# A state-space block's convolution moved ahead of its rotations and scan, with table loads reordered and a second sine table

**Profile.** One profiled execution on the slowest core, in us unless ns is written; L12 is line 12 of the kernel. 1 busy time (PEld: TensorE's weight loads), 2 busy tenths in 40 slices (PEclk: granted clock), 3 DMA queues, 4 the chain that ended last, 5 costly groups with the idle time before them and its releaser, 6 DMA issues.

```text
span 1384.7 us, 28725 instructions
## 1 busy us (share of the span) xinstructions
PE 1331.2 (96%) x10596; PEld 1212.7 (88%) x10596; DVE 946.9 (68%) x1477; ACT 578.1 (42%) x1278; POOL 550.5 (40%) x622
## 2 busy tenths in 40 slices
PE   6999899989999999999899999999999999999997
PEld 4799899988977888887899999999999997887675
DVE  6526786865368877787796766556666558676388
ACT  6523343346476766244633333333333326443120
POOL 4887868682033334132234234434234331000041
PEclk9899999999999999999999999999999999999999
DMA  9422344345356653522314543545534459995894
GB/s 343 134 83 70 107 110 116 108 113 148 95 171 203 200 192 139 163 91 77 92 48 154 193 136 126 181 138 185 187 130 134 162 182 388 372 312 213 286 324 172
DMA packets 184404, 234.60 MB, mean 169 GB/s; under 512 B 17708, under 2 KB 118640, under 8 KB 184304
## 3 DMA queue, kind: packets, MB, share of 16 engines
q1 hardware_dynamic: 180128, 221.36, 49.1%
q10 hardware_dynamic: 4176, 11.89, 2.2%
HBM read 170.29 MB, written 61.73 MB: 168 GB/s over the span
## 4 chain that ended last, share of the span: by engine, by line
PE 56%; DVE 10%; issue 3%; ACT 3%; DMA 2%; POOL 1%; POOLq 0%; ACTq 0%; SPq 0%; DVEq 0%
PE bank L2533 30%; PE bank L2447 11%; PE bank L308 3%; PE bank L1803 2%; PE bank L2464 1%; PE bank L1840 1%; ACT hp L1909 1%; PE bank L1180 1%; DVE Lc L1632 1%; PE bank L1195 1%; DVE stat L1942 1%; DVE xt L1979 1%; DVE split L2576 1%; PE bank L1237 1%; PE bank L1226 1%
## 5 line engine op out<-in xcount | busy, mean ns | idle before, releaser
L2447 PE MATMUL bank<-split 128*128 128x512 f32 x924 | 212.4, 390 | 3.7 <-DVE split L2580 3.3
L2447 PEld LDWEIGHTS bank<-split 128*128 128x128 f32 x924 | 172.7, 188 | 45.5 <-DVE split L2576 6.8
L2533 PE MATMUL bank<-Tlo,rh 128*128 128x272 f32 x640 | 184.7, 289 | 0.0
L2533 PE MATMUL bank<-Thi,rh 128*128 128x272 f32 x640 | 184.2, 288 | 0.0
L2533 PE MATMUL bank<-Thi,rl 128*128 128x272 f32 x640 | 184.0, 288 | 0.0
L308 PE MATMUL bank<-hT_hi,whi 128*128 128x384 f32 (+1 forms) x504 | 167.8, 333 | 3.8 <-DVE wlo L298 3.6
L308 PE MATMUL bank<-hT_lo,whi 128*128 128x384 f32 (+1 forms) x504 | 165.8, 329 | 0.0
L308 PE MATMUL bank<-hT_hi,wlo 128*128 128x384 f32 (+1 forms) x504 | 165.7, 329 | 0.0
L2533 PE MATMUL bank<-hT_lo,rh 128*128 128x272 f32 x480 | 138.5, 289 | 0.0
L2533 PE MATMUL bank<-hT_hi,rl 128*128 128x272 f32 x480 | 138.4, 288 | 0.0
L2533 PE MATMUL bank<-hT_hi,rh 128*128 128x272 f32 x480 | 137.9, 287 | 0.0
(11 more groups left out here) (463 smaller groups left out, 3246.7 us busy)
## 6 DMA issues: line engine op xcount, KB each, us to landing
wada<-w_ada SPq DMA_DIRECT2D x12, 2048.0 KB, 11.0
raw<-w_up SPq DMA_DIRECT2D x40, 512.0 KB, 5.1
wsum<-w_down SPq DMA_DIRECT2D x11, 1024.0 KB, 5.6
wt<-wsum SPq DMA_DIRECT2D x11, 1024.0 KB, 4.0
rW<-wt SPq DMA_DIRECT2D x44, 256.0 KB, 6.4
split<-split SPq DMA_DIRECT2D x22, 512.0 KB, 4.9
wraw<-w_in SPq DMA_DIRECT2D x21, 512.0 KB, 4.1
rows<-convrow ACTq DMA_DIRECT2D x16, 577.5 KB, 3.7
```

Source lines behind the costliest of these rows:

```text
L2447: last = pe.matmul(ps[down_bank(q, r)][:], a[:, rows], w, start=(k == 0 and m == 0), stop=(k == KH - 1 and m == 2))
L2533: last = pe.matmul(ps[banks[c]][:, 0:NC], w[:, ks], a, start=(n < 3 and k == 0 and p == 0), stop=(k == 3 and p == 2), skip_group_check=True)
```

**Starting point.**

| | before |
|---|---|
| median of 3 runs | 1387.47 us (1384.96 to 1394.6) |
| the profiled execution | 1386.77 us, span 1384.7 us |
| PE busy | 1331.2 us (96%) |
| DVE busy | 946.9 us (68%) |
| ACT busy | 578.1 us (42%) |
| POOL busy | 550.5 us (40%) |

**Computes.**

```python
h = layer_norm(x) * (1 + sc1) + sh1
u, q, k, v, z, b_raw, a_raw = jnp.split(h @ w_in, SPLITS, axis=-1)
# S5: per group a complex diagonal state of 64, x = f * (B u), then
#   state[l] = ab * state[l-1] + x[l];  y = Re(C state) + D u;  y = gelu(y), GLU
# gated DeltaNet: q, k, v go through
def causal_conv(x, buf, w):
    xp = jnp.concatenate([buf.astype(x.dtype), x], axis=1)
    y = sum(xp[:, j:j + L] * w[j] for j in range(CONV_WIDTH))   # width 4, then silu
    return y, xp[:, -(CONV_WIDTH - 1):]
```

**Change tried.** On VectorE the first three batches do a block's convolution first and then, in block 1, all three rounds of rotations and the scan (before: two rounds ahead of the convolution of block 1, the third round and the scan ahead of that of block 2). On SyncE the `Mt` loads of the batch before go behind the weight load of block 1 instead of that of block 0, and the wait for the cleared tables moves to just before them. The last batch writes its sines to a tile of its own, so GpSimd waits for one rotation fewer; and its Z comes between the second and the third chunk of its block 1.

```diff
-        (bas,), _ = seq(endA, ("bas", [8, TILES * P]))
+        (bas, phS_last), _ = seq(endA, ("bas", [8, TILES * P]), ("phS_last", [P, GB, W5]))
+        ends = lambda b: isinstance(b, int) and b == NB5 - 1
...
             def taps_table(b):
 
+                sp.wait_ge(on["cleared"], 5)
                 sp.wait_ge(on["k_evac"], count(b * 2 + 2))
...
                     sp.dma_start(wraw[:, n % 2, :].rearrange("p (k n) -> p k n", k=KD), win[:, :, bass.ds(b * P + (j + 1) * 512, P)]).then_inc(on["raw"][n % 2], 16)
+                    if n == 0 and not (isinstance(b, int) and b == 0):
+                        s5_constants(b)
+                    if n == 1 and not (isinstance(b, int) and b == 0):
+                        taps_table(b - 1)
...
-                    if n == 0 and not (isinstance(b, int) and b == 0):
-                        s5_constants(b)
-                        taps_table(b - 1)
...
             batch(0)
-            sp.wait_ge(on["cleared"], 5)
...
+            sin = phS_last if ends(b) else phS
+
             def phases():
-                pool.wait_ge(on["s5_rot"], alone(pool, count(b * 2)))
+                pool.wait_ge(on["s5_rot"], alone(pool, count(b * 2 - (1 if ends(b) else 0))))
 
                 g(pool.tensor_copy(phC[:, :, 0:HEAD], preC[:, gs, :]))
-                g(pool.tensor_copy(phS[:, :, 0:HEAD], preS[:, gs, :]))
-                grow(g, phC, phS, GB, HEAD - 1, NCH)
+                g(pool.tensor_copy(sin[:, :, 0:HEAD], preS[:, gs, :]))
+                grow(g, phC, sin, GB, HEAD - 1, NCH)
...
-        def in_block(e, slot, n):
-
-            def bank_free(c):
-                e.wait_ge(on["in_evac"], count(n * 3 + (c - 2)))
-            proj_block(e, slot, n + 1, (0, 1, 2), bank_free, hT_hi, hT_lo)
+        def in_block(e, slot, n, parts=(0, 1, 2)):
+
+            def bank_free(i):
+                e.wait_ge(on["in_evac"], count(n * 3 + (parts[i] - 2)))
+            proj_block(e, slot, n + 1, parts, bank_free, hT_hi, hT_lo, chunks=[CH[c] for c in parts])
...
-            turned(dve, cG[:, gsl, :], z, phS[:, gsl, :], 1).then_inc(on["z_read"], 1)
+            turned(dve, cG[:, gsl, :], z, (phS_last if ends(b) else phS)[:, gsl, :], 1).then_inc(on["z_read"], 1)
...
-            with pool.Fori(1, NB5) as b:
+            with pool.Fori(1, NB5 - 1) as b:
                 s5_batch_tables(pool, b, n0, 28, trigs)
+            s5_batch_tables(pool, NB5 - 1, n0, 28, trigs)
...
+                    if n == 1 and last:
+                        in_block(pe, n % 2, b * 4 + (NU + n), (0, 1))
+                        s5_Z(pe, b)
+                        in_block(pe, n % 2, b * 4 + (NU + n), (2,))
+                        s5_K(pe, b)
+                        continue
...
-                    if at == 1:
+                    if at == 1 and final:
                         s5_scan_first(dve, b)
-                    if at == (1 if final else 2):
                         s5_scan(dve, b)
...
                         split_lo(dve, sl, n + 3)
+                    if at == 1 and not final:
+                        s5_scan_first(dve, b)
+                        s5_scan(dve, b)
```

More of the change, by code:

```diff
@@ L574, in outputs @@
                 pool.wait_ge(on["ca_ready"], alone(pool, count(b + 1)))
+            sin = phS_last if ends(b) else phS
             def phases():
-                pool.wait_ge(on["s5_rot"], alone(pool, count(b * 2)))
+                pool.wait_ge(on["s5_rot"], alone(pool, count(b * 2 - (1 if ends(b) else 0))))
                 g(pool.tensor_copy(phC[:, :, 0:HEAD], preC[:, gs, :]))
-                g(pool.tensor_copy(phS[:, :, 0:HEAD], preS[:, gs, :]))
-                grow(g, phC, phS, GB, HEAD - 1, NCH)
+                g(pool.tensor_copy(sin[:, :, 0:HEAD], preS[:, gs, :]))
+                grow(g, phC, sin, GB, HEAD - 1, NCH)
             def phase_ends():
-                for x in (phC, phS):
+                for x in (phC, sin):
                     g(pool.tensor_copy(x[:, :, SAMP5:W5], x[:, :, 0:1 + SCH]))
@@ L775, in s5_scan @@
             dve.tensor_tensor(cG[:], phC[:], G[:], ALU.mult).then_inc(on["s5_rot"], 1)
-            turned(dve, sG[:], G[:], phS[:], -1).then_inc(on["s5_rot"], 1)
+            turned(dve, sG[:], G[:], (phS_last if ends(b) else phS)[:], -1).then_inc(on["s5_rot"], 1)
             dve.wait_ge(on["s5_rot"], count(b * 2 + 2))
@@ L3057, in batch @@
                         s5_Z(pe, b)
-                    if n == (1 if last else 2):
+                    if n == 2 and not last:
                         s5_K(pe, b)
```

**Predicted.** TensorE was taken as the bound, standing still only where a side chain is late. Savings of 4 + 1.5 + 1 - 0.5 = 6 us were to take 1387 to 1381 us, range 1375.5 to 1387.5.

**Outcome.** The edit cost 0.66% of the run time.

| | before | changed |
|---|---|---|
| median | 1388.53 us (20 runs) | 1397.27 us (20 runs) |
| range | 1384.73 to 1394.6 us | 1391.48 to 1401.74 us |
| the profiled execution | 1386.77 us, span 1384.7 us | 1400.84 us, span 1398.9 us |
| ratio to before | 1 | 1.0066, 95% interval 1.0054 to 1.0078 |

The change costs 8.7 us by the medians, where 6 us less had been forecast. The profiled execution of the changed kernel is one of its slower ones, so its trace shows where the time goes; the size of the loss goes by the medians.

A forecast was written before the change was run, and what follows sets the result against it.

The forecast's parts named there:

- First block: First batch: convolution first lets rotations end 3.3 us sooner, state about 4 us earlier; saves 4 us stall, most of 1.6 us clock.
- Middle blocks: Second and third batches: third rotation ends 1.5 to 2 us later, partly regained; costs 0 to 1.5 us each, hidden in the third.
- Clock behind stalls: TensorE after long stalls: low granted clock, 0.60 over 4 us and 0.50 over 5 us, costing about 1.6 and 2.5 us.
- the way to a slower kernel: Middle batches: later rotations stall Y 3 to 4 us each and drop the clock, 5 us apiece: 1391 us; no separate chance.
- Last block: Last batch: GpSimd's phases may start 1.4 us earlier, partly lost to overlap; Z moves the scan 3.5 us forward; gain about 1 us.

**Why the prediction was wrong.**

The main cause of the loss is VectorE's new order. With the old order put back in the changed kernel, and all else of the change kept, the kernel took 1384.5 us against 1397.3 us: 12.8 us. The order does two harmful things, and either alone is enough for most of the loss: with the rotations early and only the tap copy behind the scan the kernel took 1393.2 us, with the copy ahead and only the rotations late 1394.3 us.

In what follows Z is the input to the states, K the taps and Y the output, all on TensorE; the chain is VectorE's work from the sum of the rotated parts to the finished state that Y reads; BT and CA are GpSimd's tables, three long products each.

**First block, forecast to save 4 us of stall and 1.6 us of clock: wrong.** The convolution was to run from 122 to 128 us and the rotations to end near 133 us, 3.3 us sooner. The convolution ran from 122.9 to 133.0 us, 10.1 us for three taps, as it fell beside GpSimd's three CA products (2.98, 3.09 and 3.61 us), and the last rotation ended at 138.0 us, 17.9 us behind the batch's first Z matmul, where it had been 17.1 us. The stall at Y shrank from 5.5 to 3.3 us, but K now stalled 2.3 us for the rotations, and the low clock behind Y stayed. In the profiled execution with the tap copy moved ahead the batches began 3.2 us sooner and GpSimd's CA did not, so the convolution took 6.6 us; the last rotation ended 16.5 us behind Z, 0.6 us sooner than before instead of 3.3 us, and Y still stalled 3.8 us.

**Middle blocks, forecast to cost 0 to 1.5 us each: the step that failed.** The forecast had the third rotation end 1.5 to 2 us later and part of that come back, as the rotation back leaves the overlap with GpSimd's BT. Behind the batch's first Z matmul the third rotation ended 4.7 us later in the second batch and 2.0 us later in the third. From Y to Y a batch took 62.1 and 60.9 us against 56.8 and 56.3 us, 9.8 us for the two, and behind the third Y stall 2.8 us more went before the last batch's first matmul. Four things were missed:

- *Nothing came back.* The rotation back did leave the overlap with BT (1.31 and 2.62 us instead of 2.86 and 6.35 us), but a sum and two copies of 8 columns entered it (6.7 and 7.2 us for what took 1.9 us). From the sum to the finished state it took 14.4 and 15.0 us, against 14.9 us before.
- *Y had no slack, and a stall costs clock too.* Y already waited 0.5 and 1.4 us before, so the lateness went into stalls: 3.6 and 3.4 us at Y, and 0.9 us at K in the second batch. In the third it was to be hidden, as CA bounds the last block; it wasn't. Each Y stall then lowered the clock (1.5 to 1.7 us lost), which the 0 to 1.5 us left out.
- *The copy of block 2's tap weights was overlooked.* It moved behind the scan without a line of its own in the diff, being the first statement of the next block. ScalarE waited 39.3 us for it (13 us a batch). Its evictions came late, and the projection waited 2.3 us for them; its next weight split, `Ud` and the outputs' store were late too. In the second batch the next weight loads were issued 0.4 us behind the first Z matmul instead of 3.0 us ahead of it, ScalarE waited 4.3 us for its load, and the rotations stood behind that split. With the copy alone moved ahead those loads were issued 3.2 us ahead of Z again, the third rotation ended 3.1 and 2.2 us later than before instead of 4.7 and 2.0 us, and the kernel took 1394.3 us instead of 1397.3 us.
- *GpSimd's products leave the chain no room, under either order.* With BT mostly left out in the last three batches it took 9.7 to 9.9 us from the sum to the state under either order; the changed kernel had no stall at Y, and took 1379.7 us, 3.3 us more than the kernel before with the same work left out (1376.3 us). The third rotation was still 3.5 and 2.5 us later, which that room hid. So the Y stalls need BT beside the chain, but its price was the same before; how much of the 8.7 us this accounts for, the intervals leave open. The later convolution of block 0 ran beside CA and took 10.07 us against 4.96 us before. That wasn't shown to matter: in both batches the next weights reached ScalarE only behind its end (188.3 against 186.3 us, 248.7 against 248.1 us), and the kernel before with BT left out had such a convolution of 10.10 us and no stall at Y in that batch.

The Trainium skill, "SBUF — State Buffer", section "Who interferes with whom", states that a VectorE instruction with two SBUF inputs contends with a GpSimd instruction that reads SBUF, that one with at most one such input outside the two-port modes does not, and that a copy can take the shared pair, where the loser blocks for the whole instruction. The trace agrees: the taps, with two SBUF inputs, went from 1.4 to 3.4 us each beside CA; the rotations, which read one input from PSUM, took 0.59 us beside CA and 0.58 us without it; and the copy of 8 columns lasted 2.42 us beside a product of 2.40 us that began in the same moment, against 0.17 us alone.

**Clock behind stalls: right in kind.** Behind each Y stall of 3.3 to 3.6 us the granted clock was 0.72 for 6 us (1.5 to 1.7 us lost from the stall's end on, between the levels of 1.2 and 2.4 GHz), and behind stalls of 0.5 and 1.4 us it stayed at 1.00. The forecast named this as the way to a slower kernel, 3 to 4 us of stall and 5 us apiece in the middle blocks, and gave 1391 us. That is what happened: the two middle batches grew by 5.2 and 4.6 us, the third stall took 2.8 us more, and the first block gave nothing back. Its weight was set too low.

**Last block, forecast to gain 1 us: too small.** From the first matmul of the last batch to its Y it took 45.6 us before, 43.4 us changed, and 40.3 us with VectorE's old order put back in the changed kernel. In that last kernel K's stall for CA fell from 3.7 to 1.1 us and no low clock followed it, where it had cost 3.0 us before (the forecast read 2.5 us). By the medians the parts of the change outside the order gained 3.9 us. In the changed kernel K waited 2.5 us for the rotations instead, and 1.7 us of clock went behind it. The order alone, put into the kernel before, took 1394.1 us, and 43.2 us in its last batch. That it is 3.2 us faster than the whole change isn't clear of the noise; its profiled execution had no wait of the projection for evictions (2.3 us in the changed kernel) and one K stall for the rotations instead of three, and why is open.

The stalls and the clock account for most of the profiled difference: the stalls rose from 11.1 to 18.2 us and the clock's loss behind them from 4.5 to 6.6 us, together 9.2 of the 11.5 us by which the next stage (the first matmul on `y_hi`) began later; 0.8 us more were there already at the first A, ahead of any of these stalls, and 1.5 us stay open.

**What to carry to other kernels.**

Moving a long piece of work on an in-order engine also moves every small thing behind it: before moving a scan, list the copies and signals that other engines await from the same program, and put them ahead. Then lay the moved piece beside the timeline of the engine that shares its memory path, as the same copy can cost 0.17 or 2.4 us by its place, and count what enters the overlap as well as what leaves it: here the chain was as long as before. Ask how much slack the consumer has: where it already waits, lateness goes straight into a stall, here with 1.5 to 1.7 us of clock behind each. And when two halves of a reordering each cost nearly all of the loss, undoing one of them brings back little; test them in a two by two.

**What the runs showed of the hardware that had not been expected.**

- Three convolution taps of 128x1091 on VectorE took 4.1 us alone, 5 to 8.3 us partly beside GpSimd and 10.07 us wholly beside its products; a copy of 128x8 took from 0.17 to 2.42 us. The rotation products that read PSUM weren't slowed.
- Three products of 128x1024 on GpSimd (7 to 10 us) in each of three batches, off TensorE's path by their own end, lengthened VectorE's chain by 5 us and with it TensorE's stalls: with them left out for seven groups of eight, the kernel before was 11 us faster (1376.3 against 1387.3 us, measured side by side). How much of that is the later tables being ready sooner was not measured.
- What the clock costs behind a stall didn't follow the stall's length. From the end of the stall on, 1.5 us were lost behind one of 5.5 us and 3.0 us behind one of 3.7 us in the kernel before, 1.7 us behind one of 3.3 us in the changed kernel, and 2.0 us behind one of 5.3 us with VectorE's old order put back in it. Behind one of 2.3 us (the changed kernel's first K) the clock stayed at 1.00.
